# Expert gathers accumulated slot by slot, and a second projection pass run chunk by chunk: one streaming-encoder step on one core

## The chip, the cores and the metric

The kernel runs as one program on 1 core of one Trainium2 chip. The metric is the device time of the whole program in microseconds (us). Everything is float32.

## What is computed

One layer over two groups of rows: 1024 prompt rows (8 tiles of 128) and 32 sample rows (one more tile). Cut to what matters here:

```
for each tile of rows x:
    h    = rmsnorm(x)
    proj = h @ w_in                     # 1024 x 2824, six chunks of columns (five of 512, one of 264)
    mix  = [ mLSTM(proj) | sliding-window attention(proj) ]
    x    = x + mix @ w_out              # 1024 x 1024
    h2   = rmsnorm(x)
    q    = h2 @ w_q                     # 1024 x 2048, 8 heads x 2 halves x 128
    per head: top 16 of 128 keys on either half, top 16 of the 256 sums -> 16 experts, softmax g
    x    = x + sum over 8 heads x 16 experts of  g * gelu(u[e] . h2) * v[e]
y = rmsnorm(x)
```

`peer_u` and `peer_v` have 16384 rows of 1024 floats. Each row of x needs 128 rows of u and 128 rows of v, fetched by index.

## The kernel before, in words

**Slots.** The expert part sets the rhythm. 32 rows of x times 4 heads make 128 (row, head) pairs, one on each partition; two such groups cover a block of 32 rows, and there are 66 groups. A group takes 16 slots, one for each expert rank. In slot t, GpSimd (POOL) issues one indirect DMA that fetches 128 rows of u (4 KB each, for slot t+16) into one of 5 U buffers, and one for 128 rows of v (slot t) into one of 7 V buffers: 2112 gathers in all. VectorE (DVE, line 1228) multiplies the u rows with h2 (replicated in PSUM as `h2p`) and sums: the dot products of group g+1. TensorE (PE, line 1624) multiplies the v rows of group g with the weights `wk` and accumulates in `acc`. POOL issues in order: gather u waits until DVE has freed the buffer of 5 slots before, gather v until PE has freed the one of 7 slots before.

**V in pairs.** PE takes the V slots in pairs, at odd slots. Even slots accumulate in one group of 32 PSUM partitions (column group j), odd slots in another (j+2), each over both halves of 512 columns; `acc` has the partial sums of both. After two groups `gather_parts` copies the second partial sum to SBUF (ScalarE, line 794) and adds it back by two matmuls with the identity (line 1576), and DVE adds the result to x (line 1195). `spread_rows` (line 1565) writes the next 32 rows of h2 to all four partition groups of `h2p`; it waits for DVE's dots of the group before, and DVE waits for it.

**Everything else rides in the slots.** Hand-written tables (`PE_AT`, `ACT_AT`, `DVE_AT` and `slot_of`) place the steps of the next tile's mLSTM, attention, `out_proj` (line 1493, 8 steps, two in a slot), `query` (line 1511) and `score_keys` (line 1522) after the slot's own work, on each engine. A step of tile m is at `window(m) + 124 r / 100` for most tiles; tiles 3 and 4 are packed closer (0.56 and 0.60 slots for one unit of r).

**Two passes of projections.** `weights` holds w_out (8192 floats a partition) and w_q (16384), or w_in (22592), not all. Tiles 0 to 3 are projected ahead of and beside the first slots, with w_in resident. For the other five (order 5, 6, 7, the sample tile, 4) w_in is loaded again over w_out and w_q: `project_again` on the queue of SyncE (SP) loads chunks 0 and 1 (line 396) after tile 3's `out_proj`, the rest after its `query`, then x of one tile after another in one buffer (line 355). From slot `AGAIN` = 288 on, PE projects tile by tile: half a chunk (4 products, 8 matmul records) every second slot, line 1331; the sample tile packs four chunks in four column groups, line 1335. ScalarE (line 626) and DVE (line 899) copy results to one buffer, and SP stores it to `proj_scratch` (line 423). The tile projected last (tile 4) stays in SBUF. From slot 368 on, as its chunks finish, SP reloads w_out (4 MB, line 408) and w_q (8 MB, line 399), then the rotation table `rot` of tile 4 (line 364). DVE's first step for tile 4 (`gates`, line 970, slot 393) waits for `rot`.

Of the kernel before, what the change touches and what calls it, by code (L numbers as in the profile page):

```python
# [9 lines left out]
ALU = mybir.AluOpType  # L10
# [49 lines left out]

PE_AT = [("qk_transpose", 0, 5), ("gate_sums", 0, 11), ("spread_max", 0, 15), ("products", 0, 21), ("outer", 0, 25),
# [56 lines left out]
def project_at(n, c, half):  # L118

    return AGAIN + 2 * (((n - FIRST) * NC_ + c) * 2 + half) - (2 * 2 * (NC_ - 2) if n == AT_LAST else 0)  # L120


def chunks_until(n):

    return NC_ * n if n <= AT_S else NC_ * (n - 1) + 2


def copies_until(n):

    return 3 * n if n <= AT_S else 3 * (n - 1) + 1  # L130
# [30 lines left out]
def program(nc, x_prompt, x_sample, cache_k, cache_v, st_c, st_n, st_m, norm_mix_w, w_in, if_bias, mnorm_w, sinks,  # L161
# [15 lines left out]
    with ExitStack() as ctx:  # L177
# [47 lines left out]
        nr1 = sb("nr1", [P, 4, 3])  # L225
# [43 lines left out]
        x1_again = reg[:, 1024:2048]  # L269
        hT1_again = [a.rearrange("p (k t) -> p k t", k=DC) for a in (reg[:, 0:1024], weights[:, tail:tail + D])]  # L270
        po_again = weights[:, tail + D:tail + D + 512]
# [13 lines left out]
        pbank_again = [mx[:, 2 + c % 2, 0:PC[c][1]] for c in range(NC_)]  # L285
# [7 lines left out]
        win_in, x1_in, x1_again_in = [sem(f"win_in{c}") for c in range(NC_)], [sem("x1_in0"), sem("x1_in1")], sem("x1_again_in")  # L293
# [3 lines left out]
        proj_out, po_out = [sem(f"proj_out{b}") for b in range(10)], sem("po_out")  # L297
# [17 lines left out]
        stashed = sem("stashed")  # L315
# [24 lines left out]
        def _(sp):  # L340
# [7 lines left out]
            def load_x1_again(n):  # L348

                m = ORDER[n]  # L350
                if n > FIRST:
                    sp.wait_ge(h1_transposed, n)
                    sp.wait_ge(rms1_ready, n)
                for q in range(P // rows_of(m)):
                    sp.dma_start(x1_again[q * rows_of(m):(q + 1) * rows_of(m), :], x_rows(m)).then_inc(x1_again_in, 16)
# [54 lines left out]
            def project_again():  # L410

                load_x1_again(FIRST)
                sp.wait_ge(mixed_ready, FIRST)
                load_win(0)
                load_win(1)
                sp.wait_ge(query_ready, 4 * FIRST)
                for c in range(2, NC_):
                    load_win(c)
                for n in range(FIRST, AT_S):
                    load_x1_again(n + 1)  # L420
                    for c, (c0, w) in enumerate(PC):
                        sp.wait_ge(chunk_dve if c % 2 else chunk_act, copies_until(n) + c // 2 + 1)
                        sp.dma_start(proj_d[row0(ORDER[n]):row0(ORDER[n]) + P, c0:c0 + w], po_again[:, 0:w]).then_inc(po_out, 16)
                load_x1_again(AT_LAST)
                sp.wait_ge(chunk_act, copies_until(AT_S) + 1)
                for c, (c0, w) in enumerate(PC):
                    if c == 4:
                        sp.wait_ge(chunk_dve, copies_until(AT_S) + 1)
                    q = c % 4 * SUB
                    sp.dma_start(proj_d[0:DEC, c0:c0 + w], po_again[q:q + SUB, 0:w]).then_inc(po_out, 16)  # L430
                for c in range(1, NC_):
                    sp.wait_ge(chunk_ready, chunks_until(AT_LAST) + c + 1)
                    if c == 1:
                        load_wout()
                    else:
                        if c == NC_ - 1:
                            sp.wait_ge(po_out, 16 * NC_ * (TILES - 1 - FIRST))
                        load_wq(2 * (c - 2))
# [140 lines left out]
        def _(act):  # L579
# [3 lines left out]
            def rms1(m):  # L583
                a, b = m % 4 if m < FIRST else m % 2, m % 2
# [6 lines left out]
                else:  # L591
                    act.wait_ge(x1_again_in, 16 * (m - FIRST + (1 if m < AT_S else 4)))
                    act.wait_ge(query_ready, 4 * FIRST)
                    x, junk1 = x1_again, hT1_again[b]
                if m >= FIRST:
                    act.wait_ge(chunk_ready, chunks_until(m - 1))
# [5 lines left out]
            def hT1_copy(m):  # L602
# [3 lines left out]
                to, src = (hT1[m], h2p[:, 0:512]) if m < FIRST else (hT1_again[m % 2], mx[:, 0, :])  # L606
# [4 lines left out]
            def chunk_copy(m, c):  # L611
                act.wait_ge(chunk_ready, chunks_until(m) + c + 1)
                act.wait_ge(rinv1_ready, m + 1)
                scale = nr1[:, m % 4 if m < FIRST else m % 2, 2:3]
                if m == AT_LAST:
                    if c == 2:
                        S.activation(first[c], pbank_again[c].rearrange("p (h e) -> p h e", h=MH), ACT.Copy, scale=scale)
                    else:
                        S.activation(first[c], pbank_again[c], ACT.Copy, scale=scale)
                elif m >= FIRST:  # L620
                    if m > FIRST or c > 0:
                        act.wait_ge(po_out, 16 * (NC_ * (m - FIRST) + c))
# [21 lines left out]
            def first_tiles():  # L644
                rms1(1)
                for c in range(NC_):
                    if c % 2:
                        hT1_copy(c // 2) if c > 1 else rms1(2)
                    else:
                        chunk_copy(0, c)  # L650
# [1035 lines left out]
```

## Time and profile before

| | |
|---|---|
| median of 3 runs | 3188.28 us (3188.07 to 3200.43) |
| the profiled execution | 3189.95 us |
| its span, first to last instruction | 3188.2 us |
| PE / DVE / POOL / ACT busy | 77% / 67% / 63% / 17% of the span |
| DMA | 1203.34 MB, mean 377 GB/s |
| mean granted TensorE clock | 0.855 of 2.4 GHz |
| one table load on ACT | 1.283 us |

The share of busy time is a mean over stages: the first 200 us are projections without gathers, slots 288 to 392 (1062 to about 1390 us) carry the second pass, and the rest is gathers with tile work beside them. A busy POOL at 76% is a POOL that issues without a pause, since 0.94 us of a gather's 1.24 us are counted as busy.

### The profile page before, as it was taken

To read this page: it belongs to the slowest core of one execution; us is meant where nothing else is said; L and a number is where in the kernel's file an instruction comes from. 1 tells how busy PE (TensorE), PEld (TensorE's weight loads), DVE (VectorE), ACT (ScalarE), POOL (GpSimd) and SP (SyncE) were. 2 spreads that over 40 slices of the span, in tenths; PEclk is the share of its full clock that TensorE was granted. 3 is DMA by queue.
4 is the path that set the end of the run, shared out by engine and by line. 5 is a ranking of instruction groups with operands and counts; after the bars stand their busy time and mean duration, and the time that the engine had idled before them with its cause. 6 is when DMAs were issued, how large, how long until landed. Compare 5 with 4: busy or idle time off the path is not lost.

```text
span 3188.2 us, 33928 instructions
## 1 busy us (share of the span) xinstructions
PE 2460.4 (77%) x11043; PEld 995.4 (31%) x11043; DVE 2120.9 (67%) x5235; ACT 550.8 (17%) x1025; POOL 1993.9 (63%) x2128
## 2 busy tenths in 40 slices
PE   8996786788678899877866896778767786776656
PEld 4563352234224333223511341223322241121111
DVE  1257767876776476557677777876677776776763
ACT  2211112211211111112112111221122111111101
POOL 0035677767765466545677676776677676767775
PEclk9998998889889899978977887789888897778777
DMA  6379999999999999999899999999999999999998
GB/s 241 133 251 404 386 383 409 409 376 401 409 379 406 339 406 402 379 403 353 316 409 409 387 407 407 405 410 366 407 409 408 363 409 398 407 380 389 410 409 323
DMA packets 350135, 1203.34 MB, mean 377 GB/s; under 512 B 37696, under 2 KB 54344, under 8 KB 347912
## 3 DMA queue, kind: packets, MB, share of 16 engines
q0 software_dynamic: 304128, 1107.43, 88.5%
q1 hardware_dynamic: 45832, 93.74, 8.0%
q8 instruction: 89, 1.46, 0.2%
q14 instruction: 86, 0.70, 0.1%
HBM read 1186.98 MB, written 14.15 MB: 377 GB/s over the span
## 4 chain that ended last, share of the span: by engine, by line
PE 34%; DMA 28%; POOL 14%; DVE 12%; issue 8%; DVEq 4%; SPq 1%; ACT 0%; ACTq 0%; POOLq 0%
DMA ring<-in_peer_u_dram,idx 15%; DMA ring<-in_peer_v_dram,idx 11%; PE acc L1624 11%; POOL ring L566 7%; POOL ring L555 7%; DVE ring L1228 6%; PE mx L1511 5%; PE mx L1493 4%; PE mx L1331 3%; PE h2p L1565 2%; DVEq L1123 2%; PE acc L1315 2%; PE acc L1302 1%; PE acc L1576 1%; DVEq L1182 1%
## 5 line engine op out<-in xcount | busy, mean ns | idle before, releaser
L1624 PE MATMUL acc<-ring,wk 128*32 128x512 f32 x4224 | 1273.7, 737 | 646.5 <-DMA ring<-in_peer_v_dram,idx 511.7
L1228 DVE SCALAR_TENSOR_TENSOR ring<-ring,h2p 128x1024 f32<-128x1024 f32 x1056 | 1283.4, 1217 | 595.9 <-DMA ring<-in_peer_u_dram,idx 503.1
L555 POOL DMA_INDIRECT ring<-in_peer_u_dram,idx x1056 | 995.9, 943 | 687.4 <-DVE ring L1228 264.8
L566 POOL DMA_INDIRECT ring<-in_peer_v_dram,idx x1056 | 995.8, 943 | 488.5 <-issue 274.4
L1624 PEld LDWEIGHTS acc<-ring,wk 128*32 128x32 f32 x4224 | 256.6, 124 | 1476.2 <-issue 1279.1
L1511 PEld LDWEIGHTS mx<-reg,weights 128*128 128x128 f32 x1792 | 207.8, 194 | 55.4 <-issue 55.4
L1511 PE MATMUL mx<-reg,weights 128*128 128x128 f32 x1792 | 219.5, 281 | 2.0 <-DVEq L1102 2.0
L783 ACT ACTIVATE gl<-dots 128x16 f32<-128x16 f32 x66 | 14.2, 216 | 900.8 <-DVEq L1231 900.7
L1331 PE MATMUL mx<-weights,reg 128*128 128x512 f32 (+1 forms) x288 | 127.7, 588 | 2.7 <-ACTq L609 2.7
L1493 PE MATMUL mx<-weights,reg 128*128 128x512 f32 (+1 forms) x256 | 128.4, 656 | 0.0
L1565 PE MATMUL h2p<-ch,ident 32*32 32x512 f32 x528 | 76.4, 700 | 37.5 <-DVEq L1231 37.5
L1228 DVE DVE_READ_ACCUMULATOR ring<-ring,h2p 128x1 f32 x1056 | 87.3, 83 | 0.0
L1576 PE MATMUL acc<-part,ident 32*32 32x512 f32 x132 | 83.9, 766 | 3.3 <-ACTq L795 3.3
L783 ACT ACT_TABLE_LOAD x66 | 84.7, 1283 | 5.9 <-issue 0.4
L777 ACT ACT_TABLE_LOAD x58 | 74.4, 1283 | 30.8 <-DVEq L1188 24.0
L1331 PEld LDWEIGHTS mx<-weights,reg 128*128 128x128 f32 x288 | 53.7, 197 | 80.0 <-issue 75.7
L1493 PEld LDWEIGHTS mx<-weights,reg 128*128 128x128 f32 (+1 forms) x256 | 48.8, 197 | 74.4 <-issue 73.9
L743 ACT COPY pj<-mx 128x512 f32<-128x512 f32 x32 | 18.7, 585 | 298.9 <-PE mx L1511 298.9
L1195 DVE TENSOR_TENSOR xt<-xt,acc 32x1024 f32<-32x1024 f32 x33 | 40.1, 1215 | 25.9 <-PE acc L1576 25.1
L1170 DVE TENSOR_TENSOR co<-co,i2f 128x256 f32<-128x256 f32 x132 | 50.5, 424 | 6.1
L1167 DVE TENSOR_TENSOR co<-ij,iota 128x256 f32<-128x256 uint32 x132 | 50.3, 422 | 6.1 <-issue 1.4
L794 ACT COPY part<-acc 32x1024 f32<-32x1024 f32 x33 | 33.1, 1003 | 117.7 <-PE acc L1624 117.3
(297 smaller groups left out, 2276.0 us busy)
## 6 DMA issues: line engine op xcount, KB each, us to landing
weights<-in_w_in_dram SPq DMA_DIRECT2D x10, 2048.0 KB, 18.5
ring<-in_peer_u_dram,idx POOLq DMA_INDIRECT x1056, 9.0
ring<-in_peer_v_dram,idx POOLq DMA_INDIRECT x1056, 9.0
weights<-in_peer_w_q_dram SPq DMA_DIRECT2D x8, 2048.0 KB, 12.6
weights<-in_w_out_dram SPq DMA_DIRECT2D x2, 4096.0 KB, 19.8
ring<-in_peer_w_q_dram SPq DMA_DIRECT2D x8, 1024.0 KB, 5.6
xt<-in_x_prompt_dram SPq DMA_DIRECT2D x8, 512.0 KB, 6.8
ring<-in_w_out_dram SPq DMA_DIRECT2D x2, 2048.0 KB, 14.3
```

Source lines behind the costliest of these rows:

```text
L555: pool.indirect_dma_start(ring[:, n % NU, :], None, u_d, bass.IndirectOffsetOnAxis(ap=idx[:, g % 4, k:k + 1], axis=0)).then_inc(u_in[n % N ...
L566: pool.indirect_dma_start(ring[:, NU + n % NV, :], None, v_d, bass.IndirectOffsetOnAxis(ap=idx[:, g % 4, k:k + 1], axis=0)).then_inc(v_in[ ...
L777: S.activation(ew[:, :], top[:, g % 3, :], ACT.Exp, bias=ntop[:, g % 3:g % 3 + 1], accum_out=ez[:, 0:1])
L783: S.activation(gl[:, :], dots[:, g % 2, :], ACT.Gelu)
L1123: dve.drain()
L1228: V.scalar_tensor_tensor(ring[:, n % NU, :], ring[:, n % NU, :], 1.0, h2p[:, :], ALU.mult, ALU.mult, accum_out=dots[:, (g + 1) % 2, k:k + ...
L1331: last = T.matmul(pbank_again[c], hT1_again[b][:, k, :], win_s[c][:, k, :], start=k == 0, stop=k == DC - 1)
L1493: last = T.matmul(mx[0:n, 2 + half, :], t8[:, k, 0:n], w, start=k == 0, stop=k == DC - 1)
L1511: last = T.matmul(mx[:, i // 4, i % 4 * P:i % 4 * P + n], w, t8[:, k, 0:n], start=k == 0, stop=k == DC - 1)
L1565: last = T.matmul(h2p[j * SUB:(j + 1) * SUB, cols], ident[r, r], ch[m % 2][r, cols], start=True, stop=True)
L1576: last = T.matmul(acc[r, cols], ident[other, other], part[other, cols], start=False, stop=True)
L1624: last = T.matmul(acc[j:j + SUB, cols], wk[:, g % 2, i, :], ring[:, NU + (TOPK * g + i) % NV, cols], start=g % 2 == 0 and i < 2, stop=not ...
```

## The change

1. **V slots one by one.** In each slot PE multiplies that slot's v rows alone: columns 0 to 511 go to column group j, columns 512 to 1023 to j+2. Both matmuls read the same weights. The V buffer is freed in its own slot. The wait for `wk` and for `acc` moves from k = 1 to k = 0 (in the very first group it stays at slot 1). `spread_rows` moves from k = 14 to k = 15.
2. **Half of `gather_parts`.** Only columns 512 to 1023 are copied and moved, by one matmul.
3. **The second pass chunk by chunk.** w_in comes as 12 pieces (4 of the 8 row blocks of a chunk, 1 MB) through three buffers that lie, with x, the transposed tiles and the store buffers, in the place of w_q's row blocks 2 to 7. w_out and w_q's blocks 0 and 1 stay. All five tiles are normalised and transposed in the first 12 slots; then six passes (chunk order 2, 5, 0, 1, 3, 4) of 17 slots each run five jobs: halves of the tiles at +0/+2, +4/+6, +8/+10, the sample tile at +12, tile 4 at +13/+15. The sample tile splits the sum over k in four column groups; DVE copies the four parts, one matmul with `rept` adds them (+14), DVE copies the sum (+15). After each pass SP loads two pieces; after the last one three loads of w_q (2 MB each), then `rot`.
4. **One early square root** on ScalarE ahead of the last `gather_parts`.

```diff
+CHUNKS_AGAIN = [2, 5, 0, 1, 3, 4]
+JOB_AT = [0, 4, 8, 12, 13]
+PERIOD = 17
+TRANSPOSE_AT = {AGAIN - 1: FIRST, AGAIN + 2: FIRST + 1, AGAIN + 6: FIRST + 2, AGAIN + 10: FIRST + 3, AGAIN + 12: FIRST + 4}
+RMS_AT = {AGAIN - 1: FIRST, AGAIN + 1: FIRST + 1, AGAIN + 5: FIRST + 2, AGAIN + 9: FIRST + 3, AGAIN + 11: FIRST + 4}
+JOB_ACT = {0: 3, 2: 11, 4: 16}
+JOB_DVE = {1: 7, 3: 13}
+SUM_PE, SUM_DVE = 14, 15
...
             def project_again():
                 load_x1_again(FIRST)
-                sp.wait_ge(mixed_ready, FIRST)
-                load_win(0)
-                load_win(1)
                 sp.wait_ge(query_ready, 4 * FIRST)
-                for c in range(2, NC_):
-                    load_win(c)
...
+                for i in range(2):
+                    load_piece(i)
+                load_x1_again(FIRST + 1)
+                load_piece(2)
+                for p in range(NC_):
+                    for i in range(JOBS - 1):
+                        if p == 0 and i < 3:
+                            load_x1_again(FIRST + 2 + i)
+                        store_again(p, i)
+                    sp.wait_ge(chunk_ready, NC_ * FIRST + JOBS * (p + 1))
+                    for i in (2 * p + 3, 2 * p + 4):
+                        if i < 2 * NC_:
+                            load_piece(i)
+                for b in range(2):
+                    sp.wait_ge(po_again_out[b], 16 * 2 * NC_)
+                for k in (2, 4, 6):
+                    load_wq(k)
...
+            def job(p, i, half):
+                c, q = CHUNKS_AGAIN[p], JOBS * p + i
+                w, bank = PC[c][1], mx[:, 2 + q % 2, 0:PC[c][1]]
...
+                if i == 0:
+                    n = 2 * p + half
+                    pe.wait_ge(wpiece_in[n % 3], 16 * (n // 3 + 1))
+                if i == AT_S - FIRST:
+                    for a in range(2):
+                        for j in range(4):
+                            k = 2 * j + a
+                            last = T.matmul(mx[j * SUB:(j + 1) * SUB, 2 + q % 2, 0:w], hT1_again[i][:, k, 0:SUB], wpiece[(2 * p + k // 4) % 3][:, k % 4, 0:w],
+                                            start=a == 0, stop=a == 1)
...
             def gather_parts(q):
-                for half in range(2):
-                    cols = slice(half * 512, half * 512 + 512)
-                    last = T.matmul(acc[r, cols], ident[other, other], part[other, cols], start=False, stop=True)
-                last.then_inc(sub_ready, 1)
+                T.matmul(acc[r, 512:], ident[other, other], part[other, 512:], start=True, stop=True).then_inc(sub_ready, 1)
...
-                    if g >= 0 and k % 2:
-                        if k == 1:
+                    if g >= 0 and t > 0:
+                        if k == 0 or t == 1:
                             pe.wait_ge(wk_ready, g + 1)
                             if g % 2 == 0:
                                 begin_parts(g // 2)
-                        for n in (t - 1, t):
+                        for n in (0, 1) if t == 1 else (t,):
                             pe.wait_ge(v_in[n % NV], 16 * (n // NV + 1))
-                        for half in range(2):
...
+                            for half in range(2):
+                                cols, j = slice(half * 512, half * 512 + 512), (g // 2 + 2 * half) % 4 * SUB
+                                last = T.matmul(acc[j:j + SUB, cols], wk[:, g % 2, n % TOPK, :], ring[:, NU + n % NV, cols],
+                                                start=g % 2 == 0 and n % TOPK == 0, stop=g % 2 == 1 and k == TOPK - 1)
+                            last.then_inc(v_free, 1)
```

## Rows read from the trace of the kernel before

**Rows 1.** The page: GB/s in 40 slices; gathers' median us from issue to landing.

```profile
GB/s 241 133 251 404 386 383 409 409 376 401 409 379 406 339 406 402 379 403 353 316 409 409 387 407 407 405 410 366 407 409 408 363 409 398 407 380 389 410 409 323
...
ring<-in_peer_v_dram,idx POOLq DMA_INDIRECT x1056, 9.0
```

**Rows 2.** Busy time by stage: length; PE, PEld, DVE, ACT, POOL; clock; DMA share; GB/s.

```profile
300.00:944.00 644.00, 484.25 (x2385) 203.46 (x2387) 478.98 (x1193) 121.11 (x236) 447.48 (x476) 0.87 1.00 393
944.00:1062.00 118.00, 98.88 (x629) 55.22 (x625) 65.76 (x154) 22.08 (x35) 65.33 (x69) 0.89 1.01 395
1062.00:1381.00 319.00, 289.38 (x949) 98.16 (x950) 198.01 (x483) 47.10 (x78) 188.84 (x201) 0.93 0.99 386
1381.00:1618.00 237.00, 185.68 (x993) 90.17 (x993) 152.98 (x374) 48.15 (x91) 141.21 (x151) 0.85 0.94 356
1618.00:3150.00 1532.00, 1111.59 (x4842) 390.75 (x4840) 1106.31 (x2696) 246.70 (x453) 1080.70 (x1145) 0.81 1.01 399
```

**Rows 3.** The same view, short stretches around `out_proj` (the third row: `query`).

```profile
650.00:700.00 50.00, 42.77 (x127) 14.98 (x128) 34.44 (x85) 3.94 (x6) 31.18 (x35) 0.83 0.92 355
1500.00:1550.00 50.00, 44.95 (x225) 23.07 (x225) 33.39 (x79) 5.39 (x8) 28.68 (x31) 0.91 0.88 335
1550.00:1600.00 50.00, 39.98 (x348) 24.29 (x344) 26.72 (x64) 7.62 (x12) 29.94 (x32) 0.87 0.90 325
2145.00:2185.00 40.00, 36.32 (x110) 13.60 (x108) 25.65 (x60) 5.63 (x9) 21.95 (x24) 0.85 0.88 324
2490.00:2530.00 40.00, 36.16 (x101) 13.36 (x100) 26.05 (x61) 5.63 (x9) 21.58 (x25) 0.80 0.84 315
2850.00:2890.00 40.00, 32.63 (x98) 8.55 (x98) 27.11 (x65) 5.63 (x9) 22.59 (x25) 0.80 0.90 340
```

**Rows 4.** Waits over the whole span: engine line <- releaser: us, times, longest.

```profile
POOL ring L555 <- DVE ring L1228: 264.8, 293, 16.6
...
POOL ring L566 <- PE acc L1624: 192.9, 158, 7.7
```

**Rows 5.** Timeline around tile 6's `out_proj`: start, length, engine, line, count, idle before.

```profile
2141.75 3.63 PE L1624 MATMUL acc<-ring,wk 128*32 128x512 f32 x8 [4.49 <-DMA ring<-in_peer_v_dram,idx]
...
2149.01 6.10 PE L1493 MATMUL mx<-weights,reg 128*128 128x512 f32 x8
...
2156.88 7.13 PE L1493 MATMUL mx<-weights,reg 128*128 128x512 f32 x16
2157.22 0.93 POOL L566 DMA_INDIRECT ring<-in_peer_v_dram,idx  x1 [6.74 <-PE acc L1624]
...
2158.45 0.94 POOL L555 DMA_INDIRECT ring<-in_peer_u_dram,idx  x1 [0.30 <-issue]
```

**Rows 6.** The chain that ended last, 1040 to 1430 us: start, length, what.

```profile
1049.64 9.62 SPq L396
...
1064.39 26.34 DMA reg<-in_x_prompt_dram
...
1391.33 13.50 DMA rot<-in_rotation_dram
```

**Rows 7.** Waits between 944 and 1123 us, and DMA issues between 1340 and 1420 us.

```profile
DVE nr L882 <- ACTq L600: 38.3, 2, 19.7
...
weights<-in_peer_w_q_dram SPq DMA_DIRECT2D x4, 2048.0 KB, 15.3
```

**Rows 8.** Timeline of PE in the second pass: half a chunk, and one pair of V.

```profile
1319.74 3.70 PE L1331 MATMUL mx<-weights,reg 128*128 128x512 f32 x8
1323.37 1.91 PE L1624 MATMUL acc<-ring,wk 128*32 128x512 f32 x8
```

**Rows 9.** Timeline of PE: `spread_rows`, eight products for four column groups.

```profile
1415.85 1.92 PE L1565 MATMUL h2p<-ch,ident 32*32 32x512 f32 x16 [0.82 <-DVEq L1231]
```

**Rows 10.** Timeline of the last 12 us.

```profile
3177.12 1.00 ACT L794 COPY part<-acc 32x1024 f32<-32x1024 f32 x1 [23.49 <-PE acc L1624]
...
3178.20 1.90 PE L1576 MATMUL acc<-part,ident 32*32 32x512 f32 x4 [1.12 <-ACTq L795]
```

More of the change, by code:

```diff
@@ L115, in keep_at, with job_copied, again_in @@
     return 8 * TOPK * m - 52
[L118 to L130, printed above, removed]
+def job_copied(q):
+    p, i = divmod(q, JOBS)
+    return i % 2 == 1, 3 * FIRST + 3 * p + {0: 1, 1: 1, 2: 2, 3: 2, 4: 3}[i]
+def again_in(n):
+    return {FIRST: 16, FIRST + 1: 16, FIRST + 2: 32, AT_S: 16 * 5, AT_LAST: 48}[n]
 def p_landed(m):
@@ L284, in program @@
         unit_bank = [acc[:, 0:512], acc[:, 512:1024]]
-        pbank_again = [mx[:, 2 + c % 2, 0:PC[c][1]] for c in range(NC_)]
         bcol, blast = mx[:, 0, 0:4], mx[:, 0, 4:8]
@@ L296, in program @@
         chunk_act, chunk_dve = sem("chunk_act"), sem("chunk_dve")
-        proj_out, po_out = [sem(f"proj_out{b}") for b in range(10)], sem("po_out")
+        proj_out = [sem(f"proj_out{b}") for b in range(10)]
         wout_in, wq_in = sem("wout_in"), sem("wq_in")
@@ L793, in gather_parts @@
                         act.wait_ge(proj_out[b], stored(b, len(UNITS)))
-                S.copy(part[other, :], acc[other, :])
+                S.copy(part[other, 512:], acc[other, 512:])
                 act.drain().then_inc(part_ready, 1)
@@ new lines, in job @@
+                    if p == 0:
+                        pe.wait_ge(hT1_act, FIRST + i + 1)
+                        pe.wait_ge(hT1_dve, FIRST + i + 1)
+                    if q >= 2:
+                        on_dve, count = job_copied(q - 2)
+                        pe.wait_ge(chunk_dve if on_dve else chunk_act, count)
+                if i == 0:
[7 more added lines that the diff above has]
+                                            start=a == 0, stop=a == 1)
+                else:
+                    for k in range(4):
+                        last = T.matmul(bank, hT1_again[i][:, 4 * half + k, :], wpiece[(2 * p + half) % 3][:, k, 0:w], start=half + k == 0, stop=half == 1 and k == 3)
@@ L1628, in _ @@
                     for s, i, m in steps.get(t, ()):
                         mix(s, i, m)
-                    if t == AGAIN - 1:
-                        transpose1(FIRST)
-                    for n in range(FIRST, TILES):
-                        for c in range(NC_ if n != AT_S else 2):
+                    if t in TRANSPOSE_AT:
+                        transpose1(TRANSPOSE_AT[t])
+                    for p in range(NC_):
+                        for i, at in enumerate(JOB_AT):
                             for half in range(2):
-                                if t == project_at(n, c, half):
-                                    if n < AT_LAST and c == (4 if n < AT_S else 1) and half == 0:
-                                        transpose1(n + 1)
-                                    project_again(n, c, half)
+                                if t == AGAIN + PERIOD * p + at + 2 * half and (half == 0 or i != AT_S - FIRST):
+                                    job(p, i, half)
+                        if t == AGAIN + PERIOD * p + SUM_PE:
+                            sum_parts(p)
```

234 lines of the change are left out of this document (100 added, 134 removed).

## Prediction

> **What bounds the kernel now.** I read the page first. No engine is near its limit over the span, but the GB/s row has a ceiling: ten of 40 slices read 409 or 410 and none more [rows 1]. The 2112 gathers move 0.524 MB each, 1.048 MB a slot, so 409 GB/s is 2.56 us a slot. POOL, when nothing holds it, issues a gather every 1.24 us (0.94 busy, 0.30 issue, [rows 5]), 2.48 us a slot, just faster. So the queues fill until the DMA engines are saturated, and after that a short stall of POOL costs nothing; a long one lets the DMA engines run dry.
>
> That gives a ledger. For a stretch, loss = length x (1 - GB/s / 409). From [rows 2]: 644 x 16/409 = 25.2 us, 118 x 14/409 = 4.0, 319 x 23/409 = 17.9, 237 x 53/409 = 30.7 and 1532 x 10/409 = 37.5, together 115 us between 300 and 3150 us. The rest of that stretch is bytes. Only lost time and bytes can be won.
>
> Where is it lost? POOL waits 265 us on DVE for U buffers and 193 us on PE for V buffers [rows 4]; 0.3 us of each wait is the normal issue gap, which leaves 177 us (293 waits) and 146 us (158). But the ledger counts only the long ones, and around `out_proj` it loses 50 x 54/409 = 6.6, 50 x 74/409 = 9.0, 40 x 85/409 = 8.3, 40 x 94/409 = 9.2 and 40 x 69/409 = 6.7 us, and 50 x 84/409 = 10.3 us in tile 4's `query` [rows 3]. [Rows 5] show one: PE takes a pair of V (3.63 us at the lower clock), works 6.10 us and then 7.13 us on `out_proj` with one pair between, and POOL sits 6.74 us waiting for a V buffer.
>
> In the second pass PE is the near bound: 289 of 319 us busy [rows 2], 201 gathers, 100.5 slots, 3.17 us a slot.
>
> **V one by one.** The matmuls stay as many: 4 records a slot, 1056 slots. In [rows 8] a pair, 8 records, takes 1.91 us, two records at a time in two column groups. A slot alone takes half, 0.96 us, if its two halves overlap as the two slots did. No row shows a V slot alone. Its lower bound is 0.96; the upper, were the overlap lost, 1.91. The nearest row is `spread_rows`: adjacent products with the same weights for four groups, 16 records in 1.92 us [rows 9], four at a time. I take 0.96. What is won is release: the even slot's buffer is free one slot (2.56 us) and one slot's matmuls earlier, and tile work no longer holds two slots.
>
> At `out_proj` in detail: steps fall at slots 71, 73, 74, 75 of the window, 3.44 us each (eight records at 0.43, from 3.70 for eight with the last one's tail in [rows 8]), the first with some 3 us of small matmuls more. PE then needs about 20.5 us for five slots that last 12.8, so it falls back 8 us. A V buffer is wanted 7 slots, 17.5 us, after its own gather was issued; landing takes 9.0 us in the median [rows 1], so 8.5 us are there, of which a pair eats 2.56 waiting for its second slot and 1.9 to 3.6 for its matmuls, a single slot 1.0 to 1.8. The slack grows from about 3 to about 7 us. The stall of 6.74 us and the shorter one behind it become some 5 us, in pieces under 2 us that the full queues mostly hide. I take 70% of the `out_proj` losses as gone (bounds 30 and 100%) and a third of `query`, where PE is short of time itself. Before 944 us: 6.6 x 0.7 plus about 3.4 for tile 1 and the group starts, **-8 us**. After 1618: 24.2 x 0.7 plus 1.5, **-18.5** (bounds -8 and -30).
>
> Costs against it: tile steps at even slots now queue behind that slot's own V data, up to one slot later, and at k = 0 behind the wait for `wk`. Behind them wait ScalarE and DVE in the same chain of steps. Two rows of the table are 2.5 slots, 6 us, so I price it at nothing in the loose tiles, at up to 10 us in tiles 3 and 4; the margin covers it. `spread_rows` at k = 15 comes after one V slot instead of ahead of a pair: at most 0.96 us x 33 = 32 us if PE always lagged, 0 if DVE's dots come last as in [rows 9], whose matmuls waited 0.82 us for DVE. I take 0 to 3, inside the margin.
>
> **gather_parts.** Two matmuls less and half the copy, 33 times, but beside gathers. On the path only at the end: 1.00 us of copy becomes 0.55, 1.90 becomes 1.05 [rows 10], the last V takes 0.96 less, and a table load of 1.283 us goes: **-3.5 us**.
>
> **Second pass, taken as one block from 944 to 1618 us.** Bytes fall by w_out (4.19 MB) and a quarter of w_q (2.10 MB): 6.29 MB / 409 = **-15.4 us**. Losses move, piece by piece:
> - 944 to 1062: 4.2 MB of w_in no longer load beside tile 3's packed `out_proj` and `query`. But PE is busy 99 of 118 us there and sets the pace once those bytes are gone; the 10 us they took only partly return. I take 106 us for the stretch, a loss of 11 where it was 4.
> - 1062 to 1381: DVE waited 19.7 and 18.6 us (38.3, [rows 7]) for ScalarE's root of x. The second wait is for x of the second tile: its load was queued behind 7.4 MB of w_in and landed 26.34 us after its issue and 41 us after the burst began [rows 6], 192 GB/s for the queue. After the change 2.1 MB stand ahead of it: 2.6 MB / 192 = 14 us, issued at slot 285, wanted at 289. That wait goes. PE's work stays the same: per 17 slots eight halves x 3.54 = 28.3, sample 1.8, sum 0.95, V 17 x 0.96 = 16.3, spread and parts 1.5: 48.8 us or 2.87 a slot. DMA: 17.8 MB of gathers, 2.1 of pieces, 1.1 of stores, 21.0 MB / 409 = 51.4 us. The two are nearly tied, which costs something. One new wait: a pass's second piece is issued after the last job (+15) and wanted at +19, four slots, of which PE needs at least 7.3 us. 1 MB at 192 GB/s is 5.5 us, and a 2 MB load took 15.3 us [rows 7], so 5.5 to 8 us and more: 0 to 2 us late, five times, and behind it PE's V slots and so POOL. Loss 14 us where it was 17.9.
> - 1381 to 1618: the 6.3 MB of w_q now go out at once, at slot 390, with `rot` behind them: 33 us at 192 GB/s. DVE's `gates` stands at slot 393 and waits; before, `rot` landed 13.50 us after issue [rows 6]. The bytes are in the ledger already; the restart of empty queues after it costs some 6 us more than before. `out_proj` of tile 4 gives 9.0 x 0.7, `query` 3.6: 30.7 + 6 - 6.3 - 3.6 = 27.
>
> Losses 11 + 14 + 27 = 52 against 52.6 before: the block wins its bytes only, **-16 us** (bounds -50, if both halves of the pass go as smoothly as 409 GB/s, and +20).
>
> **Sum.** -8 - 18.5 - 3.5 - 16 = -46, and -4 for smaller V waits between: 3188.2 - 50 = 3138 us of span. The execution takes 1.75 us more than its span (3189.95), the median of the runs 1.67 less than that: **3138 us**.
>
> **Rivals.**
> 1. *The pass pays too.* Without the x stall and with steadier DMA the block loses only 25 us, or all of `out_proj`'s loss goes. 3138 - 27 - 10 = about 3100. For it: the 17.9 and 30.7 us are there to be had. Against: PE at 91% and DMA at 94% in the same stretch.
> 2. *Slots don't matter.* The V stalls turn into U stalls: U has 5 buffers, and POOL already waits more on DVE (265 us) than on PE [rows 4]. Then bytes and tail remain: 3188 - 15.4 - 3.5 = 3169. Against: after 1618 us the large losses all stand at V waits [rows 3, 5].
> 3. *The clock falls.* Shorter bursts of V with pauses between could leave PE at 1.2 GHz in the gather stretches. After 1618 us it is busy 1112 of 1532 us at 0.81 [rows 2]; at 0.65 that is 1112 x 0.81/0.65 = 1385 us, and the slack just won goes (+30), plus about 20 us at `out_proj`: 3188, and beyond that slower. It decides if the mean clock there falls below about 0.65. For it: a pair at the lower clock took 3.63 us where 1.91 is the fast one [rows 5, 8]. Against: work per microsecond is unchanged, and the tile steps are long. The Trainium skill, TensorE: Matmul & The Clock Gate, section "HAM oscillation — how this bites in real kernels", says that a burst of matmuls short against the DMA wait behind it starts slow every time; this change shortens the bursts, so by that rule the time is this rival's. The rows have the clock at 0.81 under pairs with pauses, neither always slow nor fast.
> 4. *The overlap is lost* (the other side). Place: line of the V matmuls, both halves one after the other, 1.91 us a slot. Price: 0.96 x 100 = 96 us in the second pass, where PE is the bound, 0.96 x 34 = 33 before it and about 20 after it: 3138 + 149 = about 3290. It decides from about 1.4 us a slot on. Against it stands [rows 9].
> 5. *Pieces and w_q late.* If the late piece takes 15.3 us like the 2 MB loads [rows 7], PE stands 7 us five times and the last burst 10 us longer: +45, 3183. Not faster.
>
> **Chances.** Forecast 0.50, rival 1 0.20, rival 2 0.15, rival 3 0.06, rival 4 0.03, rival 5 0.06. The forecast's own range is 3115 to 3160. For 8 in 10: from the low side of rival 1, 3090, to above rival 2, 3178. What a measurement of this kernel tells from no change is about 0.5%, 16 us: faster below 3172. All of the forecast and rival 1 and two thirds of rival 2: 0.80; within 0.5%: the rest of rival 2, half of 3 and most of 5: 0.12; slower 0.08.
>
> **What would show it.** Right: V records four at a time, 0.95 us at the full clock; POOL's waits on PE at a third; 400 GB/s and more in windows around `out_proj` where 315 to 355 stood; DVE's wait for the root at slot 289 under 3 us; a DVE wait of over 10 us for `rot` near slot 393; 6.3 MB less. Wrong: POOL's waits on DVE grown by as much as those on PE shrank; PE waiting on w_in pieces for over 3 us at a pass's second half; a mean clock under 0.7 after slot 464; the second pass over 330 us.

## The result, and the profile after

| | before | after |
|---|---|---|
| median of 39 runs each | 3193.67 us (3179.74 to 3204.67) | 3199.59 us (3187.14 to 3207.59) |
| ratio | | 1.0018, 95% interval 1.0010 to 1.0026 |
| span of the profiled execution | 3188.2 us | 3193.5 us |
| mean granted TensorE clock | 0.855 | 0.828 |

The change makes the kernel 0.18% slower. The interval excludes 1, but the difference is less than the 0.5% that the prediction set as the least that counts: no change. The forecast was 3138 us (3090 to 3178), faster. It was wrong.

Laying both spans side by side at the starts of DVE's dots of the same slots shows where the time went. The kernels reach slot 288 at 1061.75 and 1056.79 us, slot 390 at 1381.02 and 1392.52, slot 464 at 1617.92 and 1635.16, slot 1039 at 3152.10 and 3161.45 (one profile each):

| | before | after | difference | forecast |
|---|---|---|---|---|
| to slot 288 | 1061.8 | 1056.8 | -5 | -8, and -12 of the block |
| 288 to 390, second pass | 319.3 | 335.7 | +16 | -4, the rest |
| 390 to 464, w_q and tile 4 | 236.9 | 242.6 | +6 | of the block |
| 464 to 1039 | 1534.2 | 1526.3 | -8 | -18.5 and -4 |
| 1039 to the end | 36.1 | 32.1 | -4 | -3.5 |

(The block's -16 had 106 us for the 118 between 944 and 1062 us.) Against the forecast 15 us are missing before slot 288, 26 between 288 and 464, and 14 after it.

The page of after, the slices and three DMA rows. The columns are those of [rows 1]:

```profile
GB/s 241 132 250 411 388 395 409 404 384 407 409 381 364 317 398 370 344 340 372 314 399 402 379 404 407 409 404 408 394 395 409 379 409 398 402 408 409 402 408 339
DMA packets 348916, 1197.00 MB, mean 375 GB/s; under 512 B 37760, under 2 KB 54408, under 8 KB 346952
...
ring<-in_peer_v_dram,idx POOLq DMA_INDIRECT x1056, 8.5
...
weights<-in_w_in_dram SPq DMA_DIRECT2D x10, 1024.0 KB, 12.0
```

The bytes fell by 6.34 MB, as forecast. Slices 15 to 18 (1117 to 1437 us) read 398, 370, 344 and 340 where [rows 1] has 406, 402, 379 and 403. The second pass now runs further from the ceiling than it did.

Busy time by stage, after (columns as in [rows 2]); the second row is slots 288 to 390:

```profile
300.00:940.00 640.00, 493.24 (x2377) 193.35 (x2377) 476.90 (x1189) 118.12 (x236) 450.12 (x478) 0.83 1.01 397
1057.00:1392.00 335.00, 295.05 (x979) 101.05 (x980) 200.70 (x486) 45.66 (x81) 189.70 (x202) 0.93 0.94 358
1392.00:1485.00 93.00, 55.29 (x229) 20.82 (x227) 57.74 (x151) 22.29 (x43) 49.05 (x53) 0.78 0.94 366
1635.00:3150.00 1515.00, 1134.65 (x4794) 363.44 (x4792) 1099.41 (x2689) 239.14 (x453) 1076.69 (x1141) 0.77 1.02 402
```

The ledger of the prediction still reads them: the pass loses 335 x 51/409 = 41.8 us, where [rows 2] lost 17.9; the long last stretch loses 1515 x 7/409 = 25.9, where it lost 37.5; the first one 640 x 12/409 = 18.8 for 25.2. The slots are better, the pass is much worse.

Tiles 6, 7 and the sample tile at `out_proj`, after (40 us each, at the place where these steps now fall); their windows read 324, 315 and 340 GB/s in [rows 3]:

```profile
2161.00:2201.00 40.00, 34.35 (x110) 10.75 (x108) 30.32 (x72) 6.33 (x10) 29.37 (x31) 0.89 1.02 407
2508.00:2548.00 40.00, 33.24 (x118) 10.75 (x114) 32.06 (x77) 5.47 (x10) 28.80 (x31) 0.99 1.01 392
2861.00:2901.00 40.00, 31.76 (x112) 7.77 (x111) 30.38 (x70) 5.20 (x9) 28.45 (x31) 0.91 1.03 406
```

Their losses were 24.2 us and are 40 x (2 + 17 + 3)/409 = 2.2. In these windows the effect for which the slots were taken apart is there, larger than forecast (22 against 17). But the stretch from 1635 to 3150 us gained only 12 (ledger) or 8 (slots). Something took 10 to 14 us back. POOL's timeline between slots 464 and 1039 shows what changed: its stops of over 3 us were seven for V buffers before, 37 us together; after, they are two for V and two for U, 23 us.

The waits of after over the whole span (columns as in [rows 4], which has 264.8 and 192.9 for the two of POOL):

```profile
POOL ring L574 <- DVE ring L1245: 334.6, 312, 22.4
...
PE acc L1645 <- DVEq L1205: 232.1, 61, 7.8
POOL ring L585 <- PE acc L1645: 147.9, 204, 6.3
DVE ring L1245 <- PE h2p L1591: 105.4, 32, 8.1
```

and the same two PE/DVE rows in the trace of before:

```profile
PE acc L1624 <- DVEq L1188: 131.4, 50, 7.0
...
DVE ring L1228 <- PE h2p L1565: 67.8, 28, 6.1
```

POOL's V waits shrank by 45 us, its U waits grew by 70. Two waits between PE and DVE grew with them: PE's for the weights `wk` (line 1205 drains what line 1204 wrote) by 101 us, and DVE's for `spread_rows` by 38. Those are the two points that the change moved by a slot: `wk` from k = 1 to k = 0 and `spread_rows` from k = 14 to k = 15.

In the second pass, the waits of after:

```profile
DVE weights L919 <- PE mx L1355: 47.5, 6, 13.2
...
PE acc L1645 <- DVEq L1205: 21.4, 6, 7.8
PE mx L1355 <- DMA weights<-in_w_in_dram: 20.1, 5, 4.8
...
DVE nr L898 <- ACTq L617: 3.0, 1, 3.0
```

DVE's wait for the root of x, 38.3 us in [rows 7], is 3.0. In its place PE waits five times some 4 us for a piece of w_in, and six times for `wk`, 21.4 us in all, where it was 2.6 us in two times before.

One stop after slot 464, read from the timeline of after (tile 5's last attention steps; columns as in [rows 5]):

```profile
1801.60 1.92 PE L1645 MATMUL acc<-ring,wk 128*32 128x512 f32 x4
...
1803.45 3.78 PE L1577 MATMUL mx<-ffw,ident 8*128 8x128 f32 x16
...
1807.16 1.92 PE L1645 MATMUL acc<-ring,wk 128*32 128x512 f32 x4
...
1809.01 3.64 PE L1591 MATMUL h2p<-ch,ident 32*32 32x512 f32 x16
...
1812.72 1.22 DVE L1245 SCALAR_TENSOR_TENSOR ring<-ring,h2p 128x1024 f32<-128x1024 f32 x1 [3.85 <-PE h2p L1591]
...
1814.22 0.94 POOL L574 DMA_INDIRECT ring<-in_peer_u_dram,idx  x1 [7.76 <-DVE ring L1245]
```

Here PE is at the lower clock (1.92 us for one V slot's four records). `final_weights` (line 1577) is a tile step of slot 13. `spread_rows` stands behind it in both kernels; now a V slot stands between them too. DVE's dots of the next group wait for `spread_rows`, and POOL stands 7.76 us for a U buffer. It is the picture of [rows 5] with U in V's place.

The same place in the trace of before:

```profile
1780.95 2.05 PE L1551 MATMUL mx<-ffw,ident 8*128 8x128 f32 x16
1782.93 1.92 PE L1565 MATMUL h2p<-ch,ident 32*32 32x512 f32 x16
...
1784.91 1.22 DVE L1228 SCALAR_TENSOR_TENSOR ring<-ring,h2p 128x1024 f32<-128x1024 f32 x1 [0.28 <-PE h2p L1565]
```

There the same matmuls ran at the full clock, in 2.05 and 1.92 us instead of 3.78 and 3.64, and DVE waited 0.28 us. So two things differ at this stop, the V slot in between and the clock; the rows of rot_first below tell them apart.

### The profile page after: what moved, and what is told of

Read it like the earlier page. It is cut to its first block, busy times and chain, and to the rows that moved or that the text cites. A ratio compares the mean times of both kernels' runs of the same rounds, so it can differ in the third digit from the quotient of the medians.

```text
span 3193.5 us, 33355 instructions
## 1 busy us (share of the span) xinstructions
PE 2495.4 (78%) x10989; PEld 949.4 (30%) x10989; DVE 2119.5 (66%) x5239; ACT 537.3 (17%) x1029; POOL 1994.4 (62%) x2128
## 4 chain that ended last, share of the span: by engine, by line
PE 40%; DMA 25%; DVE 14%; POOL 9%; issue 6%; DVEq 5%; ACT 1%; SPq 0%; ACTq 0%; POOLq 0%
PE acc L1645 13%; DMA ring<-in_peer_u_dram,idx 12%; DMA ring<-in_peer_v_dram,idx 10%; PE mx L1537 7%; DVE ring L1245 6%; POOL ring L574 5%; PE mx L1355 5%; POOL ring L585 4%; PE mx L1519 3%; DVEq L1140 2%; PE h2p L1591 2%; PE acc L1329 2%; DMA weights<-in_w_in_dram 2%; PE acc L1316 1%; DVE wk L1204 1%
## 5 line engine op out<-in xcount | busy, mean ns | idle before, releaser
L1645 PE MATMUL acc<-ring,wk 128*32 128x512 f32 x4224 | 1340.8, 745 | 616.0 <-DMA ring<-in_peer_v_dram,idx 379.3
L1645 PEld LDWEIGHTS acc<-ring,wk 128*32 128x32 f32 x4224 | 207.5, 122 | 1517.4 <-DMA ring<-in_peer_v_dram,idx 832.0
L1537 PE MATMUL mx<-reg,weights 128*128 128x128 f32 x1792 | 229.5, 283 | 1.5 <-DVEq L1119 1.2
L1355 PE MATMUL mx<-weights 128*128 128x512 f32 (+1 forms) x288 | 126.7, 584 | 0.0
L1519 PE MATMUL mx<-weights,reg 128*128 128x512 f32 (+1 forms) x256 | 120.2, 615 | 0.0
L1355 PEld LDWEIGHTS mx<-weights 128*128 128x128 f32 x288 | 53.4, 195 | 75.1 <-issue 73.5
L1355 PE MATMUL mx<-weights,reg 128*128 128x512 f32 (+1 forms) x96 | 50.5, 680 | 20.1 <-DMA weights<-in_w_in_dram 20.1
L919 DVE TENSOR_SCALAR weights<-mx,nr 128x512 f32<-128x512 f32 (+1 forms) x12 | 8.5, 708 | 63.4 <-PE mx L1355 47.5
```

The source lines that it names most:

```text
L1355: last = T.matmul(bank, hT1_again[i][:, 4 * half + k, :], wpiece[(2 * p + half) % 3][:, k, 0:w], start=half + k == 0, stop=half == 1 and k ...
L1519: last = T.matmul(mx[0:n, 2 + half, :], t8[:, k, 0:n], w, start=k == 0, stop=k == DC - 1)
L1537: last = T.matmul(mx[:, i // 4, i % 4 * P:i % 4 * P + n], w, t8[:, k, 0:n], start=k == 0, stop=k == DC - 1)
L1645: last = T.matmul(acc[j:j + SUB, cols], wk[:, g % 2, n % TOPK, :], ring[:, NU + n % NV, cols], start=g % 2 == 0 and n % TOPK == 0, stop=g ...
```

## The experiments

Edits are against after, unless said otherwise. Each ratio is to before, on the same chip; "less than after" is the difference between two such ratios, that of the run and after's 1.0018. Times by slots are read from one profile of each kernel.

**slots_alone and pass_alone: the two halves of the change.** The first is the kernel before with parts 1, 2 and 4, the second the kernel after with the V pairs, the whole `gather_parts` and `spread_rows` at k = 14 put back.

```diff
 slots_alone, against before
-                    if k == TOPK - 2 and g % 2 == 0 and g + 2 < GROUPS:
+                    if k == TOPK - 1 and g % 2 == 0 and g + 2 < GROUPS:
...
-                    if g >= 0 and k % 2:
-                        if k == 1:
+                    if g >= 0 and t > 0:
+                        if k == 0 or t == 1:
...
-                        for n in (t - 1, t):
+                        for n in (0, 1) if t == 1 else (t,):
 pass_alone, against after: the same lines the other way round
```

> The kernel before with V slot by slot, half of gather_parts, spread_rows at k = 15 and the early root; the second pass as before. Theory 1 (the slots win, the new second pass gives it back): the stretches outside the pass gain what the changed kernel gained there (about 5 us before slot 288, 8 after slot 464, 2 at the end) and the old pass stays at 319 us or less: about 3178, 12 to 20 us faster than before. Theory 2 (slot by slot hurts where PE and DVE are tied closely, the pass included): the pass itself grows by 10 us or more with the old loads too, and the whole is within 5 us of before.

> The changed kernel with V in pairs, both halves of gather_parts and spread_rows at k = 14 again; only the second pass is new. Theory 1: slots 288 to 390 take 330 us or more, PE waits on pieces of w_in over 15 us in all, DVE waits over 15 us for the rotation table, and the whole is 10 to 20 us slower than before. Theory 2: the pass is no slower than the old one (319 us), less the 15 us of bytes: 5 to 15 us faster than before.

Measured: slots_alone 3191.77 us, ratio to before 0.9992 (0.9978 to 1.0005); pass_alone 3194.02 us, 1.0001 (0.9989 to 1.0013). Neither half wins anything, and neither is much worse than before. So one wrong term doesn't explain it: each half has a cost that eats its own gain. For slots_alone that is theory 2 of its expectation; pass_alone fits neither of its two, since its pass is no longer than the old one and the whole is no faster. In slots_alone slots 288 to 390 take 333.4 us though the pass is the old one, 14 more than before; in pass_alone 318.9. Their DMA moved 366 and 379 GB/s there, 386 before. PE's waits in that stretch, in slots_alone:

```profile
PE acc L1619 <- DVEq L1189: 38.5, 7, 9.1
```

and in pass_alone:

```profile
PE mx L1355 <- DMA weights<-in_w_in_dram: 17.0, 5, 5.0
...
PE acc L1651 <- DVEq L1205: 4.0, 2, 2.7
```

The price of the slots in the pass is the wait for `wk`: 38.5 us against 4.0. The new pass has its own: 17.0 us of waiting for pieces.

**rot_first: `rot` loaded ahead of w_q** (its old line, which came behind w_q, is taken out).

```diff
+                sp.dma_start(rot[:, :], rot_tab[row0(FIRST):row0(FIRST) + P, :]).then_inc(p_in, 16)
                 for k in (2, 4, 6):
```

> The changed kernel with the rotation table of tile 4 loaded ahead of the three w_q loads instead of behind them. If DVE's wait at slot 393 (POOL stands 22 us there) costs time of its own, the run is 10 to 15 us faster than the changed kernel. If the 6.3 MB of w_q set the time there anyway, it wins under 5 us, and the gathers' rate in the 30 us behind slot 390 stays near 200 GB/s.

Measured: 3194.85 us, 1.0007 (0.9993 to 1.0021), about 3.5 us less than after, which lies within the two intervals. `gates` waited 21.8 us for `rot` in after (8.2 before); in rot_first that wait is gone, and slots 390 to 400 take 39.5 us instead of 45.3. In the same stretch (1392 to 1485 us) DVE now waits for gathers:

```profile
DVE ring L1245 <- DMA ring<-in_peer_u_dram,idx: 14.5, 4, 6.6
```

The 6.3 MB of w_q have to pass the DMA engines either way; a wait of 21.8 us was worth 3 to 6.

This trace also separates the two causes of the stop at 1814 us in after. The place is the same slot (528), `spread_rows` is at k = 15 as in after, but PE is at the full clock there:

```profile
1797.48 2.04 PE L1577 MATMUL mx<-ffw,ident 8*128 8x128 f32 x16
...
1800.44 1.92 PE L1591 MATMUL h2p<-ch,ident 32*32 32x512 f32 x16
...
1802.43 1.22 DVE L1245 SCALAR_TENSOR_TENSOR ring<-ring,h2p 128x1024 f32<-128x1024 f32 x1 [1.26 <-PE h2p L1591]
...
1803.93 0.94 POOL L574 DMA_INDIRECT ring<-in_peer_u_dram,idx  x1 [0.35 <-DVE ring L1245]
```

DVE waits 1.26 us, POOL 0.35. Two tiles further on (slot 784) the clock is full again and POOL's wait for its U buffer is 0.30 us; at the tile between them (slot 656) PE is at the lower clock, and POOL stands 7.66 us. At this place the position alone does not stop POOL; together with the lower clock it does.

**no_pieces: w_in's pieces 3 to 11 are not loaded** (the projections are then computed from columns that are already there, so 8.9 MB of loads are left out).

```diff
-                        if i < 2 * NC_:
+                        if i < 3:
                             load_piece(i)
...
-                    pe.wait_ge(wpiece_in[n % 3], 16 * (n // 3 + 1))
+                    pe.wait_ge(wpiece_in[n % 3], 16)
```

> The changed kernel, leaving out the loads of w_in's pieces 3 to 11 (the matmuls read what the first three left, so five of six chunks of the last five tiles are computed from the wrong columns). 9 MB less, 22 us at 409 GB/s, and no wait of PE on pieces. Theory 1 (late pieces set the pace of the pass): slots 288 to 390 fall from 336 to about 300 us, PE's wait on pieces (20 us) goes. Theory 3 (the pass is bound by the ties between PE, DVE and ACT in each 17 slots): it falls by under 15 us, and DVE still waits over 40 us on PE's jobs.

Measured: 3171.65 us, 0.9942 (0.9922 to 0.9961), 24 us less than after by the ratios. Slots 288 to 390 take 307.5 us instead of 335.7. The bytes left out are worth 8.9/409 = 22 us at the ceiling; 28 were won there, at 362 GB/s, so it is waiting and not bandwidth alone.

**wk_k1: the wait for `wk` back at k = 1.** Slot 0's V waits for slot 1, so only this one slot of 16 is paired.

```diff
-                    if g >= 0 and t > 0:
-                        if k == 0 or t == 1:
+                    if g >= 0 and k > 0:
+                        if k == 1:
                             pe.wait_ge(wk_ready, g + 1)
...
-                        for n in (0, 1) if t == 1 else (t,):
+                        for n in (t - 1, t) if k == 1 else (t,):
```

> The changed kernel with V slot 0 of each group taken together with slot 1, so that PE waits for the weights at k = 1 as it did before, and slot 0's tile work and projection job run ahead of the wait. Theory A (the wait at k = 0 is what slot by slot costs in the pass): PE's wait for the weights between slots 288 and 390 falls from 21 us to under 8, the pass from 336 to about 322 us, the whole by 12 to 18 us, to about 3183. Theory B (slot by slot costs PE time of its own there, by more starts and fills): the wait falls, the pass stays above 330 us.

Measured: 3183.57 us, 0.9961 (0.9948 to 0.9974); against after about 18 us less. Slots 288 to 390 take 317 us, and PE's waits there are

```profile
PE mx L1355 <- DMA weights<-in_w_in_dram: 16.9, 4, 4.4
...
PE acc L1645 <- DVEq L1205: 6.1, 3, 3.5
```

Most of the wait for `wk` is gone (21.4 in after) and the pieces' stays.

**spread_k14: `spread_rows` back at k = 14.**

```diff
-                    if k == TOPK - 1 and g % 2 == 0 and g + 2 < GROUPS:
+                    if k == TOPK - 2 and g % 2 == 0 and g + 2 < GROUPS:
```

> The changed kernel with spread_rows at k = 14 again, ahead of that slot's V and tile steps. If its place at k = 15 turned V stalls into U stalls, POOL's waits on DVE after slot 464 fall from 118 us towards 80, DVE's waits for h2p go back below 70 us in all, the two stops of 8 us near 1805 and 2488 us go, and the time falls by 5 to 12 us. If the U stalls come from DVE's own work, now that V no longer gives it pauses, under 3 us.

Measured: 3190.58 us, 0.9991 (0.9980 to 1.0002), some 8.6 us less than after. DVE's wait for `h2p` over the span is 93.2 us (105.4 in after), slots 288 to 390 take 329.8 and slots 464 to 1039 1523.1. The time came as expected, what was to carry it did not: DVE's wait was to fall below 70 us, and POOL's U waits after slot 464 from 118 to 80; they are 121. The two stops of 8 us, at slots 528 and 784, got shorter, 5.90 and 5.47 us, and did not go.

**pieces_early: the first of a pass's two new pieces is loaded as soon as its buffer is free**, after the first half of tile 4's job, two slots earlier and alone.

```diff
                     for i in range(JOBS - 1):
...
+                        if i == 3 and p < NC_ - 1:
+                            sp.wait_ge(piece_used, p + 1)
+                            load_piece(2 * p + 3)
                         store_again(p, i)
                     sp.wait_ge(chunk_ready, NC_ * FIRST + JOBS * (p + 1))
...
+                elif i == JOBS - 1:
+                    last.then_inc(piece_used, 1)
```

> The changed kernel with the second piece of the next chunk issued as soon as the last job's first half is done (slot +13) instead of after its second half (+15), 2 slots or some 6 us earlier. If late pieces cost time, PE's wait on them (20 us, five times 4) falls to near 0 and the pass by 10 to 20 us. If PE then waits elsewhere (weights, copies, V data), under 5 us.

Measured: 3178.71 us, 0.9938 (0.9925 to 0.9951), some 25 us less than after, as much as no_pieces. Slots 288 to 390 take 313.4 us, 22 less than in after. PE waits for no piece there any more, and still for `wk`:

```profile
PE acc L1649 <- DVEq L1207: 21.2, 6, 7.3
```

**all_four: wk_k1, spread_k14, pieces_early and rot_first together.**

> The changed kernel with the four edits together: weights waited for at k = 1, spread_rows at k = 14, the piece two slots earlier, the rotation table ahead of w_q. If the four losses are separate and add: 30 to 45 us faster than the changed kernel, about 3155 to 3165, below both kernels. If they stand in for each other (whatever goes, the next wait takes over): within 15 us of the changed kernel.

Measured: 3158.78 us, 0.9877 (0.9861 to 0.9894), 39 us less than before and about 45 less than after: it beats both kernels. The single edits add to 18 + 8.6 + 25 + 3.5 = 55; whether they overlap or the difference is noise, the intervals don't tell. Slots 288 to 390 take 306.5 us and slots 464 to 1039 1523.5. The pass, in the view of [rows 2]:

```profile
1054.00:1362.00 308.00, 286.90 (x982) 96.98 (x983) 204.12 (x490) 46.51 (x85) 190.85 (x203) 0.97 1.01 392
```

And at slot 528, with `spread_rows` back at k = 14 and PE at the lower clock:

```profile
1769.44 3.78 PE L1581 MATMUL mx<-ffw,ident 8*128 8x128 f32 x16
...
1773.15 3.64 PE L1595 MATMUL h2p<-ch,ident 32*32 32x512 f32 x16
...
1778.36 0.94 POOL L576 DMA_INDIRECT ring<-in_peer_u_dram,idx  x1 [5.91 <-DVE ring L1247]
```

The stop is still there, about 2 us shorter. All_four has three such stops after slot 464, at slots 528, 656 and 784, 5.90 to 6.15 us each.

**slots_fixed and pass_fixed: each half again, with its own waits put back** (slots_alone with wk_k1 and spread_k14; pass_alone with pieces_early and rot_first).

> The kernel before (old second pass) with V slot by slot and half of gather_parts, but the weights waited for at k = 1 and spread_rows at k = 14. If the wait at k = 0 was all that slot by slot cost in the pass, the pass is back at 319 us or less (333 with the wait at k = 0) and the whole is 12 to 20 us faster than before, about 3176 to 3182. If it is under 8 us faster, slot by slot costs something else too.

> The kernel before with the new second pass (V in pairs, both halves of gather_parts, spread_rows at k = 14), the second piece two slots earlier and the rotation table ahead of w_q. The 15 us of bytes and the piece waits come through: 12 to 25 us faster than before. Together with slots_fixed it should add up to the 39 us of all_four.

Measured: slots_fixed 3170.49 us, 0.9914 (0.9899 to 0.9929), 27 us less than before; pass_fixed 3181.96 us, 0.9954 (0.9936 to 0.9971), 15 us less. Their sum, 42, is all_four's 39 within the intervals. Slots_fixed won more than its expectation said (12 to 20), but its pass takes 323.5 us, where 319 or less was expected if the wait at k = 0 was all that single slots cost there. Of the 14 us that slots_alone lost in the pass the two edits gave back 10, and 4 stay open. In slots_fixed POOL's waits over the span are

```profile
POOL ring L555 <- DVE ring L1229: 364.8, 328, 15.6
...
POOL ring L566 <- PE acc L1619: 94.2, 180, 5.9
```

The V waits are half of those in [rows 4], and the U waits are the longest of all these kernels, in one that is 27 us faster. They are short (1.1 us each), and slots_alone, with 359.1 us of them, won nothing. The mean granted clock of this profile is 0.829, like after's. Its span, 3176.3 us, is that of the slowest of its runs, and 12 of the 27 us are to be seen in it between slots 464 and 1039 (1522.4); how the rest splits over the stages is not settled by one profile.

**u6v6: all_four with six U and six V buffers** instead of five and seven.

```diff
-NU = 5
-NV = 7
+NU = 6
+NV = 6
```

> all_four with 6 U and 6 V buffers instead of 5 and 7. If U buffers are what POOL now waits for (118 us on DVE against 48 on PE after slot 464), the waits on DVE halve, slots 464 to 1039 fall from about 1523 us towards 1505, and the whole is 10 to 25 us faster than all_four. If DVE's own pace or the DMA engines set the rest, it is within 5 us; if V needs its seventh buffer, slower.

Measured: 3182.08 us, 0.9949 (0.9933 to 0.9965), 23 us more than all_four. The waits change places:

```profile
POOL ring L587 <- PE acc L1649: 368.2, 294, 8.4
...
POOL ring L576 <- DVE ring L1247: 64.6, 132, 6.4
```

That POOL waits longest for U buffers does not mean that a U buffer is what is short: V's seventh is worth 23 us more than U's sixth. The run does not tell what a sixth U buffer beside seven V buffers would bring.

## Why the prediction was wrong

**The gain of each half came out near its forecast as a whole, but not stage by stage.** V one by one, `gather_parts` and the tail were priced at -8 - 18.5 - 3.5 - 4 = -34, and slots_fixed shows -27 (-23 to -32 by the interval). The block of the second pass was -16, pass_fixed shows -15 (-9 to -20). The sum of -50 stands against all_four's -39. After slot 464 the profiles show 8 us won in after, 11 in all_four and 12 in slots_fixed, where -18.5 and -4 had been forecast: this term was mis-sized by half, also with the waits put back. The three `out_proj` windows won 22 us where 17 were forecast, a V slot alone took 0.98 to 1.05 us at the full clock and 1.92 at the lower, half of a pair, as forecast. The bytes, the x stall (3.0 us) and the tail (-4) came as written. What ate these gains are three waits that the sum put at nothing or nearly so: the one for `wk`, the one for the pieces and the one for `spread_rows`.

**The step that failed first: "so I price it at nothing in the loose tiles, at up to 10 us in tiles 3 and 4; the margin covers it"**, the sentence on the costs of the wait for `wk` at k = 0. It had the mechanism and not the place where it costs. DVE makes `wk` of group g inside the group's slot 1, behind that slot's dots:

```
                    if k == 1 and g >= 0:
                        weigh(g)
```

So at k = 0 PE stands for something that its partner does one slot later, and what is queued behind the wait is slot 0's tile step, or in the second pass a job, whose result ScalarE or DVE wait for. The room between steps was read from the tables for the loose tiles, and not for slots 288 to 390, where PE is busy 91%. The wait there went from 2.6 us to 21.4 in after and 38.5 in slots_alone, whose pass grew from 319 to 333 us with the old loads. Putting this wait alone back, in wk_k1, gave 18 us. The term should have been +18 instead of 0.

**`spread_rows` at k = 15, "I take 0 to 3, inside the margin"**, was 8.6 us. The upper bound of 32 was in the text; the choice was made by [rows 9], one place where DVE was last. Where `final_weights` stands in slot 13, PE is last: DVE waits for it 0.28 us in before, 1.26 in rot_first at the full clock and 3.85 in after at the lower one.

**The pieces, "0 to 2 us late, five times", "5.5 to 8 us"**: they land after 12.0 us in the median, 14.7 in the pass, and PE waits five times, 20.1 us together. The estimate took 192 GB/s for the queue from a time when it had 7.4 MB of loads in it. Beside the gathers of the pass the two pieces issued together (2.1 MB) move at about 2.1/14.7 = 143 GB/s, an estimate from the median. The waits came through whole: pieces_early took them away and gave 25 us, 22 of them in the pass. Rival 5 had this mechanism at 45 us and 0.06; its size was too large, its chance too small.

**`rot`** waited 21.8 us, as the list of signs said ("over 10 us"), and was priced at 6; rot_first gives 3.5. This one was right.

**The stretch before the pass, "I take 106 us for the stretch"**, did not come: pass_alone and pass_fixed reach slot 288 at 1059.0 and 1063.0 us, before at 1061.8. The gain shows in the pass instead, which takes 308.5 us in pass_fixed and 319.3 before.

Added up: all_four's -39, and what its four edits gave back one by one, 55 us less what they overlap, here 45, make the +6 that were measured.

**The rivals.** Rival 2, V stalls that turn into U stalls, is half true of after: U waits +70 us, V waits -45, and "POOL's waits on DVE grown by as much as those on PE shrank" was on the list of signs. But five U buffers did not keep the slots from winning: slots_fixed has still longer U waits and is 27 us faster, and a sixth U buffer at V's cost loses 23. The long V stops after slot 464 did turn into long U stops in part (stops over 3 us: 37 us before, all for V; 23 in after, 16 of them for U; 21 in slots_fixed, all for U).

Rival 3, the clock, is true in part: it fell from 0.81 in [rows 2] to 0.77 in the long stretch, and not below the 0.65 or 0.7 of the prediction. The Trainium skill, TensorE: Matmul & The Clock Gate, section "HAM oscillation — how this bites in real kernels", says that bursts of matmuls that are short against the DMA wait behind them start at the slow clock every time. With bursts half as long the trace agrees in direction only: the V slots run now at one clock, now at the other. The rival was priced by the mean, and it acts in places. `final_weights` of tiles 5, 6 and 7 (slots 528, 656 and 784) took 3.78 us instead of 2.05, so ran at the lower clock, in 25 of 30 places of the ten kernels with single V slots, and in one of nine of the three with pairs; POOL's U stops of over 5 us after slot 464 are at these slow places, at every one of them where there are five U buffers, and nowhere else (u6v6, with six, has the slow places and no such stop). Among the five kernels that keep both moved waits, slots 464 to 1039 take 1522.5 us with one such stop (rot_first), 1526.3 and 1526.5 with two, 1527.0 and 1528.3 with three. By that a stop costs 2 to 4 us (an estimate from one profile each), and the two of after 4 to 8 of the 10 to 14 us that were taken back; the rest stays open. Single slots won 27 us in slots_fixed all the same, at 0.78 there.

Rival 4 is false: four records of a V slot alone take half of a pair's time. Rival 1 did not come; all_four, with 392 GB/s in its pass, stays at 3158.78 us against its 3100.

That the mispriced waits add up to almost exactly the gain is chance; that each half came to nothing (0.9992 and 1.0001) is shown.

## What to carry to other kernels

When a step is moved by one slot in an in-order queue, price it at the tightest stage, not at the usual one: list what stands behind it there, and ask whether the engine has any spare time to absorb it. A load that is issued when its buffer comes free should be priced by its landing time beside saturated gathers, and issued per buffer, not per pair. A total of waits is no loss: POOL waits 359 us for U buffers in slots_alone and 365 in slots_fixed, which is 25 us faster by the ratios; count GB/s against the ceiling, and the long stops one by one. And look at the clock where a stop is, not at its mean: the same steps at the same slot stopped POOL for 7.76 us at the lower clock and not at all at the full one.

## What the runs showed of the hardware

- 1 MB loads on SP's queue beside indirect gathers that fill the DMA engines landed after 12.0 us in the median over the span and 14.7 us in the pass, a 0.5 MB load of x after 9.8 there; gathers of 0.52 MB landed after 8.1 (U) and 8.3 (V) in the same stretch.
- Two column groups with the same weights, 512 columns each, overlap as two slots with different weights do (two of these rows, a chain step and a timeline row of after, are below): 0.98 to 1.05 us for four records at the full clock, 1.92 at the lower.
- With V in single slots the mean granted clock of the long stretch went from 0.81 to 0.77, and PE's busy time per microsecond from 0.726 to 0.749 ([rows 2]: 1111.59 of 1532; after: 1134.65 of 1515).
- A mean clock hides where it is low. Sixteen matmuls of `final_weights` took 2.05 us at the full clock and 3.78 at the lower, sixteen of `spread_rows` 1.92 and 3.64, and with five U buffers POOL stood over 5 us at every place of the second kind and at none of the first.

The chain of after at 1030 us and its timeline at 2174 us, one V slot each at the full clock:

```profile
1030.25 0.98 PE acc L1645 x4
```

```profile
2174.25 1.05 PE L1645 MATMUL acc<-ring,wk 128*32 128x512 f32 x4
```
